# The front of the first FFN in another order: four chunks over both panels, the downs of blocks 0 and 1 behind them, and three loads and two sums moved

### Which function is being tuned?

```python
def swiglu(u, w1, w3, w2):
    return (jax.nn.silu(u @ w1) * (u @ w3)) @ w2

# x is 1 x 1024 x 1024, FFN width 2816, all float32
mods = silu(c) @ w_ada + b_ada              # nine vectors: shift, scale, gate of three sub-layers
u = h * (1 + sc1) + sh1
f = swiglu(u, ffn1_w1, ffn1_w3, ffn1_w2)
h = layer_norm(ALPHA * h + 0.5 * (1 + gt1) * f, ln1_g, ln1_b)
u = h * (1 + sc2) + sh2
z = u @ w_in + b_in                         # q, k, v and the pooling columns
y = concat(windowed_attention(z), multiscale_pool(z)) @ w_out + b_out
h = layer_norm(ALPHA * h + (1 + gt2) * y, ln2_g, ln2_b)
u = h * (1 + sc3) + sh3
f = swiglu(u, ffn2_w1, ffn2_w3, ffn2_w2)
h = layer_norm(ALPHA * h + 0.5 * (1 + gt3) * f, ln3_g, ln3_b)
```

### Which lines change?

The front takes chunks 4 to 7 one at a time over both panels, where it took them in pairs, panel by panel. On TensorE down(2) and down(3) stand directly behind down(1), ahead of up(4). On ScalarE and VectorE the split of panel 2 stands behind gated_high(3) and gated_low(3). The fourth w2 block (d3) is loaded ahead of panel 5, and panels 7 and 8 are each one place or more further ahead (w7 ahead of a9, w8 ahead of d7 as before but without w7 at its side). Two sums of the second late w_ada piece are taken at ("A", 3, 2) and no longer at ("A", 4, 1).

```diff
--- before.py
+++ after.py
@@ -69,7 +69,7 @@
 
 
 TAKE = {
-    ("A", 2, 0): 4, ("A", 3, 1): 2, ("A", 4, 1): 2, ("A", 4, 2): 4, ("A", 5, 0): 1, ("A", 5, 1): 2, ("A", 5, 2): 2, ("A", 6, 0): 3, ("A", 6, 2): 3,
+    ("A", 2, 0): 4, ("A", 3, 1): 2, ("A", 3, 2): 2, ("A", 4, 2): 4, ("A", 5, 0): 1, ("A", 5, 1): 2, ("A", 5, 2): 2, ("A", 6, 0): 3, ("A", 6, 2): 3,
     ("A", 7, 1): 2, ("A", 8, 0): 3, ("A", 8, 1): 1, ("A", 8, 2): 3, ("T", 0): 5, ("T", 1): 2, ("T", 4): 1, ("B", 0): 1, ("B", 1): 1,
     ("B", 2): 2, ("B", 3): 4, ("C", 9, 1): 7, ("C", 10, 1): 1,
 }
@@ -95,7 +95,7 @@
 
 
 LOADS = (
-    "d0 w2 d1 w3 a4 d2 w4 w5 d3 a5 w6 d4 a6 a7 d5 a8 a9 d6 w7 w8 d7 w9 a10 d8 w10 a11 d9 a12 "
+    "d0 w2 d1 w3 a4 d2 w4 d3 w5 a5 w6 d4 a6 a7 d5 a8 w7 a9 d6 w8 d7 w9 a10 d8 w10 a11 d9 a12 "
     "a13 d10 z0 z1 z2 o0 a14 o1 a15 g0 g1 g2 g3 d11 g4 d12 g5 d13 g6 d14 g7 d15 g8 d16 g9 d17 "
     "g10 d18 d19 a16 a17 l0 m0"
 )
@@ -567,34 +567,34 @@
 
             pe.wait_ge(c_ok, 1)
             stay_busy(TR + 1, 4)
-            def first_panels(w, q):
+            def first_panels(w, k0, k1):
 
                 for tile in range(2):
-                    mm = panel_product(bank(2 * w + tile), w, tile, 2 * q, 2 * q + 2, U1, per=1, first=tile == PREV)
-                    if q == EARLY - 1:
+                    mm = panel_product(bank(2 * w + tile), w, tile, k0, k1, U1, per=1, first=tile == PREV)
+                    if k1 == KC:
                         mm.then_inc(up_done, 1)
 
-            first_panels(0, 0)
-            first_panels(0, 1)
+            first_panels(0, 0, 2)
+            first_panels(0, 2, 4)
             stay_busy(0, 2)
-            first_panels(1, 0)
+            first_panels(1, 0, 2)
             stay_busy(0, 2)
-            first_panels(1, 1)
-            for q in (2, 3):
+            first_panels(1, 2, 4)
+            for k in range(KC // 2, KC):
                 for w in range(FIRST):
-                    first_panels(w, q)
+                    first_panels(w, k, k + 1)
             for tile in range(2):
                 gated_transposes(tile)
             down(0)
             gated_transposes(2)
             down(1)
             gated_transposes(3)
+            down(2)
+            down(3)
             up(4)
-            down(2)
             up(5, 0, 4)
             gated_transposes(4)
             up(5, 4, KC)
-            down(3)
             for e in range(FRONT + 2, E2):
                 up(e, 0, 4)
                 gated_transposes(e - 1)
@@ -854,11 +854,11 @@
             gated_high(1)
             silu(2)
             silu(3)
-            high_part(2, 0, 4)
             gated_high(2)
             for j in range(2):
                 w2_high(1, j)
             gated_high(3)
+            high_part(2, 0, 4)
             for i in BUSY:
                 silu(2 * i)
                 high_part(i + 1, 0, 2)
@@ -1112,10 +1112,10 @@
             gated_low(1)
             gate_product(2)
             gate_product(3)
-            low_part(dve, 2, 0, 4)
             gated_low(2)
             w2_low(1, 0, 2)
             gated_low(3)
+            low_part(dve, 2, 0, 4)
 
             def more(*place):
```

### Where does the old version spend its time?

How to read it: one execution, slowest core, us unless ns; L and a number is a source line. 1 busy time by engine, 2 the same in 40 slices (tenths; PEclk the granted TensorE clock), 3 DMA queues, 4 the chain that set the end, 5 groups by cost and what they waited for, 6 DMA issues and landing times.

```text
span 391.7 us, 4476 instructions; the slowest of 8 cores (387.1 to 391.7 us)
## 1 busy us (share of the span) xinstructions
PE 356.2 (91%) x1636; PEld 282.1 (72%) x1636; DVE 316.5 (81%) x501; ACT 196.8 (50%) x307; POOL 8.0 (2%) x17
## 2 busy tenths in 40 slices
PE   3437999999899999899999999999899999999992
PEld 1315677888688888688888887885577888887862
DVE  0557887691949975979799999998899989987976
ACT  2118247242443544424452573658479677777310
POOL 0000010000000000000000011000000000000011
PEclk9986999999999999999999999999999999999998
DMA  7999999999999999989899999899899999999941
GB/s 202 313 305 340 337 326 337 334 315 322 328 338 305 313 320 333 335 296 330 288 307 288 332 348 308 322 288 338 287 300 336 331 341 342 342 335 342 346 163 55
DMA packets 14359, 121.10 MB, mean 309 GB/s; under 512 B 1425, under 2 KB 2577, under 8 KB 6530
## 3 DMA queue, kind: packets, MB, share of 16 engines
q1 hardware_dynamic: 13586, 118.10, 91.0%
q0 software_dynamic: 752, 2.73, 2.2%
HBM read 120.29 MB, written 0.52 MB: 308 GB/s over the span
## 4 chain that ended last, share of the span: by engine, by line
PE 54%; DMA 25%; DVE 15%; SPq 2%; issue 1%; ACT 1%; POOL 1%; DVEq 0%; ACTq 0%
DMA piece<-ada 15%; PE ps L467 10%; PE ps L469 10%; PE ps L468 10%; PE ps L514 6%; PE ps L516 6%; PE ps L515 6%; DMA w_raw<-down 5%; DMA raw<-up 5%; DVE low L363 4%; DVE piece L989 4%; PE ps L512 2%; DVE w_lo L967 1%; PE ps L493 1%; PE ps L658 1%
## 5 line engine op out<-in xcount | busy, mean ns | idle before, releaser
L467 PE MATMUL ps<-high,u_hi 128*128 128x512 f32 (+1 forms) x296 | 119.8, 405 | 11.8 <-DVE low L363 10.8
L363 DVE TENSOR_TENSOR low<-raw,high 128x1024 fp32r<-128x1024 f32 (+1 forms) x100 | 115.4, 1199 | 10.7 <-ACT high L765 10.1
L469 PE MATMUL ps<-high,u_lo 128*128 128x512 f32 (+1 forms) x296 | 115.6, 390 | 0.0
L468 PE MATMUL ps<-low,u_hi 128*128 128x512 f32 (+1 forms) x296 | 115.4, 390 | 0.0
L765 ACT ACTIVATE high<-raw 128x1024 fp32r<-128x1024 f32 (+1 forms) x100 | 97.7, 1039 | 6.0 <-DMA raw<-up 6.0
L989 DVE SCALAR_TENSOR_TENSOR piece<-piece,c_row 128x1024 f32<-128x1024 f32 x72 | 84.8, 1220 | 17.6 <-DMA piece<-ada 17.6
L467 PEld LDWEIGHTS ps<-high,u_hi 128*128 128x128 f32 x296 | 56.2, 190 | 25.7 <-DVE low L363 12.1
L469 PEld LDWEIGHTS ps<-high,u_lo 128*128 128x128 f32 x296 | 56.0, 189 | 11.9
L468 PEld LDWEIGHTS ps<-low,u_hi 128*128 128x128 f32 x296 | 56.3, 190 | 10.6 <-issue 0.5
L967 DVE TENSOR_TENSOR w_lo<-w_raw,w_hi 128x1024 fp32r<-128x1024 f32 x34 | 40.1, 1220 | 19.1 <-ACT w_hi L772 19.1
L514 PE MATMUL ps<-w_hi,gt_hi 128*128 128x512 f32 (+1 forms) x142 | 51.9, 366 | 1.8 <-DVE gt_lo L976 1.7
(11 more groups left out here) (124 smaller groups left out, 259.2 us busy)
## 6 DMA issues: line engine op xcount, KB each, us to landing
raw<-up SPq DMA_DIRECT2D x22, 2048.0 KB, 22.7
piece<-ada SPq DMA_DIRECT2D x18, 2048.0 KB, 17.4
w_raw<-down SPq DMA_DIRECT2D x17, 1024.0 KB, 13.7
raw<-w_in SPq DMA_DIRECT2D x2, 2048.0 KB, 16.9
raw<-w_out SPq DMA_DIRECT2D x2, 2048.0 KB, 14.1
third_raw<-down SPq DMA_DIRECT2D x3, 1024.0 KB, 17.4
piece<-down SPq DMA_DIRECT2D x2, 1024.0 KB, 24.6
h<-x_rows SPq DMA_DIRECT2D x2, 512.0 KB, 11.4
```

The lines of the kernel that those rows point to most:

```text
L363: eng.tensor_tensor(low[s][:, k, 0:n], raw[s][:, k, 0:n], high[w % HIGH][:, k, 0:n].bitcast(f32), ALU.subtract).then_inc(low_ok, 1)
L467: pe.matmul(out, x_h, high[hs][:, k, 0:n], start=(k == 0), stop=False)
L468: pe.matmul(out, x_h, low[ls][:, k, 0:n], start=False, stop=False)
L469: mm = pe.matmul(out, x_l, high[hs][:, k, 0:n], start=False, stop=(k == last))
```

### How long did it take before?

| | |
|---|---|
| three runs | 389.59, 390.95, 409.71 us; median 390.95 us |
| profiled execution | 393.47 us, span of its slowest core 391.7 us |
| cores, same execution | 387.1 to 391.7 us, granted clock 0.981 to 0.985 of full speed |
| TensorE busy | 356.2 us, 91% |
| VectorE, ScalarE busy | 316.5 us, 81%; 196.8 us, 50% |
| DMA | 121.10 MB, mean 309 GB/s; queue of the big loads 91.0% |
| chain that ended last | TensorE 54%, DMA 25%, VectorE 15% |

### Did it help?

Change in run time: +1.2%.

The changed kernel took 394.27 us (median; 394.06 to 411.52 in 4 runs) where the kernel before, timed beside it, took 390.27 us (388.64 to 409.71 in 4 runs). The ratio is 1.0115, 95% interval 1.0066 to 1.0164: about 1% slower.

The account below looks back on a forecast made before the run. Behind the front, TensorE and the big loads (DMA share near 1.00) were taken to bound the kernel at once. About +0.5 us net at 107 us and 0.9 us credited for panel 7 gave about -0.4 us: 390.5 us, range 387.5 to 393.8.

Parts of the forecast that it names:

- front: In the front TensorE waits twice for a chunk's input; four products per chunk instead of pairs fill both waits, about 1.1 us.
- wait for the split of w2 block 1: Directly behind the front, down(2) comes some 6 us sooner and needs this split; TensorE stands about 0.7 us.
- VectorE's four sums: Sums for the first late piece fall at 83 to 88 us, ahead of what step 6 needs; may cost 2 us.
- forgiven where the kernel before waited too: At 96 to 108 us TensorE already lost 1.35 us, partly forgiving the sums' cost; net at 107 us about +0.5 us.
- panel 7, and all else up to the last transposes of the first FFN: At 152 to 164 us TensorE lost 1.59 us; panel 7 comes about 6 us sooner, w2 block 6 later; credited 0.9 us.
- The other side: w2 block 6 lands near 150 us, panel 7 waits behind it, sums' 2 us unforgiven: 394 us; slower by over 2%: 0.04.

### Why was the prediction wrong?

The main cause of the loss is that the change made two things late at which TensorE then stood. First, the downs of block 1 went ahead of up(4), and VectorE's four sums fell into the stretch in which step 5's product and panel 3's low part were due: with the split of w2 block 1 these are four new waits of 0.93, 0.72, 0.69 and 0.46 us on every core, which delay the work behind them by about 3.8 us. The kernel with the new front, the moved downs and the fourth w2 block ahead of panel 5, but the other loads and sums as before, had a mean span of 389.8 us where the new front alone had 387.2 us. Second, panel 7 ahead of a9 (a piece of w_ada) and w2 block 6 made w2 block 6 the last to land, and its split had to be done ahead of panel 7's: the new front with this order alone had 389.5 us beside 387.5 us of the kernel before. With the four sums taken where VectorE was idle and the load order and the two sums put back the kernel had 386.9 us beside 387.5 us (-0.5 ± 0.8 us), so with these two mended no loss is left that the runs resolve.

In the traces (means of eight cores, counted from the first matmul of the front) the terms of the forecast came out so. The two costs are differences between runs with and without the wait; what was forgiven is what is left of the sum at step 10. Terms are rounded.

| term | forecast, us | measured, us |
|---|---|---|
| front | -1.1 | -1.5 |
| wait for the split of w2 block 1 | +0.7 | +1.3 |
| VectorE's four sums | +2.0 | +2.5 |
| forgiven where the kernel before waited too | -1.1 | -0.9 |
| sum up to step 10 | +0.5 | +1.3 |
| panel 7, and all else up to the last transposes of the first FFN | -0.9 | +0.5 |
| sum | -0.4 | +1.8 |

Point by point:

- **The front, forecast -1.1 us: right, and larger.** From the first matmul of the front to the transposes of step 3 it took 34.7 instead of 36.2 us. That gain was real: alone, the new front kept it up to the end of the first FFN in the trace.
- **The wait for the split of w2 block 1, forecast 0.7 us: right in its cause, too small.** TensorE's idle time was 0.93 us, and step 6 came about 1.3 us later by it: from step 3 to step 6 it took 32.0 us with this wait alone and 30.7 us without any. ScalarE's half can start only behind gated_high(2), and VectorE's half took 2.36 us.
- **The four sums, forecast "may cost 2 us": right in its cause, somewhat small.** The waits were 0.72, 0.69 and 0.46 us. With the sums moved to where VectorE stood idle for 6.48 us the stretch from step 3 to step 6 took 32.0 instead of 34.5 us.
- **The forgiven part, forecast 1.1 of these us: about right, 0.9 us by what is left at step 10.** The 1.35 us of idle TensorE at 96 to 108 us, on which it rested, was that of the slowest core of the kernel before; on the eight cores it was 0 to 1.55 us, 0.6 us in the mean. So the size was near by some luck: the mean idle time was less than half, and it too delays by more than it lists. At step 10 the changed kernel was 1.3 us behind, where +0.5 us was forecast, mostly because the two costs above were larger.
- **Panel 7, forecast -0.9 us: this step failed, sign and all.** The prediction saw that w2 block 6 would be later and that ScalarE and VectorE take it first, and still credited a gain. The loads share one queue that was busy for 98% of the time or more from 95 to 148 us (mean of eight cores) in two kernels that have the new front and differ in this order alone, so the reorder had next to no idle time of the queue to use. In a pair on one chip (the new front alone, and with this order and the two moved sums besides) the last of the three loads was there 114.7 and 115.2 us after the first matmul of the front, but panel 7's split started at 114.7 and at 117.8 us. Behind panel 7 the wait ends at once in its own split; behind w2 block 6 it ends in 2.0 us on ScalarE (2.35 us on VectorE), a gate copy of 0.58 us and a silu, all ahead of panel 7's split. TensorE's waits at 148 to 162 us were 0.6 us before, 1.1 us in the changed kernel, and 3.1 us with the new front and this order alone. From step 10 to the last transposes of the first FFN the changed kernel took 0.5 us more than the kernel before; with the order and the two sums put back it took about 1 us less than as changed.
- **Not foreseen: the queue of loads ran partly dry.** The moved downs delay the steps and sums that give buffers back. From 95 to 148 us the changed kernel moved 310 GB/s where the kernel before moved 326. It is a consequence of the late sums: with them taken early the rate was 325 GB/s. By itself it cost little up to 162 us: with the load order of panel 7 and the two sums put back the share stayed at 0.93 and TensorE's waits at 148 to 162 us were 0.2 us.
- **The other side was named.** The strongest way to a slower kernel was w2 block 6 landing near 150 us with panel 7 behind it and the sums' 2 us unforgiven, at 394 us. ScalarE got w2 block 6 at 145.1 to 150.2 us on the eight cores, and the kernel took 394.27 us. The path is the one named: the split of w2 block 6 stood ahead of panel 7. That the number fits so well is in part luck, since part of the sums' cost was forgiven after all, and the traces show 1.8 us of loss up to the end of the first FFN and not 4. It should have been the likeliest case, not the far edge.

The two losses do not add. With the new front alone the last transposes of the first FFN (step 21) came at 190.9 us. On the same chip the moved downs cost 3.4 us beyond that, and the load order with the two moved sums 3.1 us; all together, in the trace of the changed kernel, they cost 4.2 us, not 6.5. A kernel that is already late by the first waits less at the second: 1.1 us at 148 to 162 us where the order without the moved downs has 2.4 us. That is why taking away either one helped little: 0.8 us at step 21 for the load order and its sums, 1.4 us for the four sums, 2.8 us for both.

On DMA: with the new front and panel 7 ahead, w2 block 6 was issued at 128.34 us on one core, behind panel 7 and a9, and used at 147.43 us; with the new front alone it was issued at 128.95 us on one core, without panel 7 ahead of it, and used at 140.76 us. The Trainium skill, "DMA: Bandwidth & Descriptors", section "Queues, rings and completion order", says that each DMA engine consumes descriptors in ring order; the traces agree with it, 19.1 against 11.8 us for the same 1 MB.

What stays open: of the 1.15% (about 4.5 us) the two profiled executions show 1.8 us at step 21 and 0.9 us in the span. Part of the rest may be that the profiled execution of the kernel before was one of its longer ones (393.47 us, where its others beside it took 388.64 to 390.95 us); those have no trace, so this is not shown. Whether the front's gain reaches the end time was not resolved (-0.6 ± 0.9 us), nor how the two moved sums act on their own. The fourth w2 block ahead of panel 5 was only run together with the moved downs, so its share in their cost is not shown either.

### What carries over to other kernels?

When every load shares one busy queue, moving one ahead mostly changes which is last, so ask what work stands between the landing of the new last one and the matmul that waits: here a w2 block that must be split ahead of a panel was the worse last load, since panel 7's split started 2.6 us after that load was there, and not at once. When TensorE's order is moved, list what the other in-order engines do in the new idle stretch and in the new tight one, and move the filler work (here four sums of 1.22 us) along with it. And price a wait by all cores: a landing wait of 1.35 us on the slowest core was 0.6 us in the mean. Price a delay by the starts of the work behind it and not by the idle time that the profile lists: four listed waits of 2.80 us in all delayed it by about 3.8 us.

### What did the runs show of the hardware?

Moving only the order of instructions and loads left every new engine-to-engine wait behind the front equal on eight cores within 0.05 us, while waits that end in a landing varied widely between cores of one execution: in the changed kernel w2 block 6 reached ScalarE 114.4 us after the first matmul of the front on one core and 118.2 us after it on another, and ScalarE's wait for it was 4.59 to 8.58 us. The matmuls that follow each other without a wait start 0.23 us apart and are listed with 0.39 us each, so the idle time listed before a late matmul is less than what it delays.
